# A three-part transformer block on one core: the 512-column matmul streams read their moving operand from two stretches by turns

## The chip, the cores and the metric

The program runs on one core of a Trainium2 chip. The metric is the device time of one execution in microseconds, the median of the runs shown. The profile is of one execution, taken by the hardware profiler.

## What is computed

The reference takes 256 tokens of width 1024 through a first block (an mLSTM mixer beside a windowed attention, attention to a memory, and a product-key expert layer) and then through two more layers, each a mixer and a gated feed-forward net. Two pieces matter here.

The expert layer picks 16 of 16384 experts for each head and token:

```python
u = expert_down[eidx]
a = jax.nn.gelu(jnp.einsum('thkd,td->thk', u, xb), approximate=False)
coef = (g * a.astype(jnp.float32)).astype(xb.dtype)
return jnp.einsum('thk,thkd->td', coef, expert_up[eidx])
```

The kernel gathers nothing. It multiplies all tokens by all of `expert_down`, spreads the gates over the 16384 experts, so that unchosen ones have coefficient zero, and multiplies the 256 x 16384 coefficients by all of `expert_up` (16384 x 1024).

The feed-forward nets have an inner width of 2816; the gated activations (256 x 2816) are multiplied by `ffn_w_down_2` (2816 x 1024).

## The kernel before

**Tiling.** P is 128, T is 256 tokens in TB = 2 blocks of 128, and D is 1024. Products in this kernel are in the type float32r, one matmul instruction for each piece. To keep float32's precision an operand is split: ScalarE rounds it to a high half (`whi`, `hi_u`), VectorE subtracts that from the original for a low half (`wlo`, `lo_u`, `lo_up`). TensorE then does three matmuls for each piece: high by high, high by low, low by high. Some small products stay in plain float32; there each matmul comes as two instructions in the trace.

**The second pass** is the multiplication by `expert_up`. The host packs it as 128 units of 128 experts x 1024 columns, units 128 to 255 of the array `experts`. SP's queue loads a unit into `raw_u`, line 1693 (ScalarE) makes `hi_u` from it, line 2429 (VectorE) `lo_u` or `lo_up`. For each unit `up_half` (lines 1046 to 1058) is called for two token blocks and two halves of 512 columns: the stationary operand is 128 x 128 of the coefficients (`chi`, `clo`), the moving operand is 512 columns of the unit, and the output is a whole PSUM bank of 512 columns that is accumulated over all 128 units. So a unit costs 12 matmuls of 512 columns. The last unit is written out in another order (lines 1077 to 1092): its first half in lines 1081 and 1084, its second half by `up_half` again.

**The down slots** are the feed-forward down products (function `ffn`, `three` at lines 645 to 649 called from line 1230). The host packs `ffn_w_down_2` in 11 slots for each of the two layers; a slot is two blocks of 128 rows x 1024 columns. For each slot there are two halves of 512 columns, two token blocks, two row blocks and three matmuls, 24 in all, with the gated activations (`gh`, `gl`) as the stationary and the slot (`whi`, `wlo`) as the moving operand.

**All other products** in float32r have moving operands of 256 columns or fewer. In the first pass the expert unit is stationary and the normed tokens (`xh`, `xl`) move.

**What sets the order.** Each engine has its own program, written out in order, with semaphores between them. TensorE's order is that of the loops above. A unit or slot is freed for the next one when its first matmul (or, in the slots, the first of the piece after it) has ended.

**Where the operands lie.** SBUF places are assigned by hand. The helper `Area.beside(at, by)` pads so that a tensor begins at a given distance from `HIGH_AT` modulo 128 words. `HIGH_AT` is where `whi` and `hi_u` begin. The stationary operands of the 512-column matmuls (`chi`, `clo`, and `gh`, `gl`) are placed at distance 0, the operands that meet in the 256-column matmuls mostly at a distance of 16 or -16 words. In every matmul before the change the moving operand is one contiguous run of words in each partition.

Of the kernel before, what the change touches and what calls it, by code (L numbers as in the profile page):

```python
# [36 lines left out]
P = 128  # L37
D = 1024
# [13 lines left out]
UNIT = KD * P  # L52
RAW_U = 4
HIGH_U = 3
# [159 lines left out]
def program(nc, t):  # L214
    with ExitStack() as ctx:
# [159 lines left out]
        hi_u = units("hi_u", HIGH_U, UNIT, dt=F32R)  # L375
# [21 lines left out]
        def pair_halves(q):  # L397
            return (chi0[:, :, :], clo0[:, :, :]) if q == 0 else (chi[:, q % 2, :, :], clo[:, q % 2, :, :])
# [198 lines left out]
        def _(pe):  # L597
# [13 lines left out]
            def drained(stage, *which):  # L611

                for i in which:
                    _, b, u = turn(stage, i)
                    pe.wait_ge(bank_drained[b], u + 1)

            def slot(name, i, width=256, k=KD):

                n = SLOT_OF[name] + i
                pe.wait_ge(S("weights_split"), n + 1)  # L620
                return [w.rearrange("p (k n) -> p k n", k=k) for w in (whi[:, n % HIGH, :], wlo[:, n % LOW, :])]
# [93 lines left out]
            banks, of = [], []  # L715
# [3 lines left out]
            for tb in range(TB):  # L719
                pe.wait_ge(S(f"x_loaded{tb}"), 16)  # L720
                for k in range(KD):
                    i, c = k // 2, k % 2
                    mm = pe.transpose(banks[i][:, c * T + tb * P:c * T + (tb + 1) * P], h[:, tb, k * P:(k + 1) * P], ident)
# [4 lines left out]
            for i in range(4):  # L728

                if i < 3:  # L730
                    pe.wait_ge(S("first_low"), i + 1)
                    w = [x.rearrange("p (k n) -> p k n", k=KD) for x in (whi[:, 0, :], wlo[:, 0, :])]
                else:
                    w = slot("in", 0)
# [17 lines left out]
            w = slot("in", 2)  # L752
# [294 lines left out]
            def up_half(c, w, half, tb):  # L1047
                q, j = c // 2, c % 2
                tok = slice(tb * P, (tb + 1) * P)
                c_hi, c_lo = [x[:, j, tok] for x in pair_halves(q)]  # L1050
                out, cs = banks[2 * half + tb][:, :], slice(half * 512, (half + 1) * 512)
                first = pe.matmul(out, c_hi, w[0][:, cs], start=(c == 0), stop=False)  # L1052
                pe.matmul(out, c_hi, w[1][:, cs], start=False, stop=False)  # L1053
                mm = pe.matmul(out, c_lo, w[0][:, cs], start=False, stop=(c == P - 1))  # L1054
                if c == P - 1:
                    cur["b"] = of[2 * half + tb]
                    close(mm)
                return first
# [16 lines left out]
                    unit_done(mm, P + P - 2)  # L1075

            pe.wait_ge(S("unit_high"), P + P)
            hi = hi_u[:, (P + P - 1) % HIGH_U, 0:512]
            for tb in range(TB):
                for x in pair_halves(P // 2 - 1):  # L1080
                    pe.matmul(banks[tb][:, :], x[:, 1, tb * P:(tb + 1) * P], hi, start=False, stop=False)
            last.append(unit(P + P - 1))
            for tb in range(TB):
                mm = pe.matmul(banks[tb][:, :], pair_halves(P // 2 - 1)[0][:, 1, tb * P:(tb + 1) * P], last[1][1][:, 0:512],
                               start=False, stop=True)
                cur["b"] = of[tb]
                close(mm)
# [122 lines left out]
            def ffn(layer, res):  # L1210
                for i in range(1, 22):
                    chunk_T(f"up{layer}", i, f"up{layer}", i, normed[5 + 2 * layer])
                    if i == 1:
                        spread_roots(5 + 2 * layer)
                banks, of = [], []
                for i in range(4):
                    banks.append(open_(res, i))
                    of.append(cur["b"])
                for i in range(11):
                    w = slot(f"down{layer}", i, D, 2)  # L1220
                    pe.wait_ge(S("ffn_gated"), 22 * layer + 2 * i + 2)
                    for half in range(2):
                        for tb in range(TB):
                            if i == 10 and layer == 0 and half + tb == 2:
                                drained(res, 0, 1)
                                for q in range(2):
                                    norm_T(6, h, q)
                            for k in range(2):
                                kk = 2 * i + k
                                mm = three(banks[2 * half + tb][:, :], [x[:, kk, tb * P:(tb + 1) * P] for x in gated_of[layer]],  # L1230
                                           [p[:, k, half * 512:(half + 1) * 512] for p in w], kk == 0, kk == 21)
                            if i == 10:
                                cur["b"] = of[2 * half + tb]
                                close(mm)
                    free_slot()
# [1644 lines left out]
def pack(inp):  # L2880

    g = {k: np.asarray(v) for k, v in inp.items()}
    one = lambda k: g[k].reshape(g[k].shape[1:]) if g[k].shape[0] == 1 else g[k]

    def slots(w):

        out = []
        for a in range(0, w.shape[1], 256):
            piece = w[:, a:a + 256]
            piece = np.pad(piece, ((0, 0), (0, 256 - piece.shape[1])))  # L2890
            out.append(piece.reshape(KD, P, 256).transpose(1, 0, 2).reshape(P, -1))
        return out

    def down(w):

        return [w[i:i + 256].reshape(2, P, D).transpose(1, 0, 2).reshape(P, -1) for i in range(0, w.shape[0], 256)]

    def up(w):

        f = w.shape[1] // 2  # L2900
        return slots(np.concatenate([np.concatenate([w[:, a:a + P], w[:, f + a:f + a + P]], 1) for a in range(0, f, P)], 1))

    w_in = one("w_in")
    zeros = lambda n: np.zeros((D, n), np.float32)

    order = np.concatenate([np.arange(hd * HALF, (hd + 1) * HALF) for c in range(4) for hd in (c, c + 4)])

    gates = [w_in[:, 1536:1540], zeros(28), w_in[:, 1540:1544], zeros(P - 36)]
    w_in = np.concatenate([w_in[:, 0:512]] + gates + [w_in[:, 2056:2184], w_in[:, 1544:2056][:, order],
                           w_in[:, 2184:2312], zeros(P), w_in[:, 512:1536]], 1)  # L2910
    w_out = one("w_out")
    w_out = np.concatenate([w_out[0:512], w_out[512:][order]], 0)
    w_odd = g["odd_w_in_2"][0]
    w_xv = slots(one("w_xv"))

    w_even = g["even_w_in_2"][0]
    w_even = np.concatenate([w_even[:, 0:1024], w_even[:, 1536:3584], w_even[:, 1024:1536]], 1)
    ws = (slots(w_in) + slots(one("w_xk")) + w_xv[0:1] + slots(w_out) + w_xv[1:2] + slots(one("w_xq")) + w_xv[2:4]
          + slots(one("w_xo")) + slots(one("w_pq")) + slots(w_even) + slots(g["even_w_out_2"][0])
          + up(g["ffn_w_up_2"][0]) + down(g["ffn_w_down_2"][0]) + slots(w_odd[:, :256]) + slots(w_odd[:, 3072:]) + slots(w_odd[:, 256:3072])  # L2920
          + slots(g["odd_w_out_2"][0]) + up(g["ffn_w_up_2"][1]) + down(g["ffn_w_down_2"][1]))
    assert len(ws) == N_SLOTS
    cols = np.zeros((P, N_COLS), np.float32)

    def put(name, a):
        cols[:a.shape[0], COLS[name][0]:COLS[name][0] + COLS[name][1]] = a

    chan = lambda a: a.reshape(-1, P).T
    for name, a in [("g_mix", g["g_mix"][0]), ("g_cross", g["g_cross"][0]), ("g_mem", g["g_mem"][0]),
                    ("g_ffn", g["g_ffn"][0]), ("mix0", g["mix_norm_g_2"][0]), ("mix1", g["mix_norm_g_2"][1]),  # L2930
                    ("ffn0", g["ffn_norm_g_2"][0]), ("g_final", g["g_final"]), ("ffn1", g["ffn_norm_g_2"][1]), ("conv_b", g["conv_b"][0]),
                    ("cb0", g["ffn_conv_b_2"][0]), ("cb1", g["ffn_conv_b_2"][1])]:
        put(name, chan(a))
    for name, a in [("conv_w", g["conv_w"][0]), ("cw0", g["ffn_conv_w_2"][0]), ("cw1", g["ffn_conv_w_2"][1])]:
        put(name, a.reshape(a.shape[0], -1, P).transpose(2, 1, 0).reshape(P, -1))
    put("b_i", g["b_igate"].reshape(4, 1))
    put("b_f", g["b_fgate"].reshape(4, 1))
    put("sb_q", np.tile(g["sb_q_gain_2"][0], 2)[:, None])
    put("sb_k", np.tile(g["sb_k_gain_2"][0], 2)[:, None])
    rows = np.concatenate([g["g_mhead"][0], g["sinks"][0], g["ret_out_gain_2"][0], g["gla_out_gain_2"][0], g["g_final"]])  # L2940
    down_units = g["expert_down"][0].reshape(P, P, KD, P).transpose(0, 3, 2, 1).reshape(P, P, UNIT)
    experts = np.concatenate([down_units, g["expert_up"][0].reshape(P, P, UNIT)], 0)
    return {
        "x": g["x"][0], "mem": g["mem"][0], "weights": np.stack(ws), "cols": cols, "rows": rows,
        "const": constants(),
        "keysT": np.stack([g["sub_keys1"][0].T, g["sub_keys2"][0].T], 1),
        "experts": experts,
        "walpha": np.concatenate([g["gla_w_alpha_2"][0], g["gla_b_alpha_2"]], 0),
    }
# [20 lines left out]
```

## Time and profile before

| | |
|---|---|
| runs | 1656.46, 1658.44, 1660.88 us; median 1658.44 us |
| the profiled execution | 1657.3 us |
| its span (first to last instruction) | 1655.1 us |
| TensorE (PE) busy | 1640.6 us, 99% of the span |
| its weight loads (PEld) busy | 1534.4 us, 93% |
| VectorE (DVE), ScalarE (ACT), GpSimd (POOL) busy | 1256.8, 964.8, 243.7 us |
| DMA | 323.41 MB, mean 195 GB/s |
| granted TensorE clock, mean | 0.999 of full speed |

How to read it: a matmul's duration in the trace runs from the start of its reading to a modelled end, and consecutive matmuls overlap. The mean duration of a group is therefore more than what a matmul costs; the cost is the distance from one start to the next, here called the pitch. Two starts that lie far apart, with the number of matmuls between them, give it.

### The profile page before, as it was taken

Reading aid. Unit: us, or ns where it says so; the run is one execution under the profiler, and the core shown is the slowest. Engines: PE = TensorE matmul, PEld = TensorE weight load, DVE = VectorE, ACT = ScalarE, POOL = GpSimd, SP = SyncE. Lnnn points to the kernel's source line nnn. Section 1 sums busy time; section 2 is a strip of 40 time slices with the busy share of each in tenths; the row PEclk is TensorE's granted clock in tenths of the full one; section 3 lists DMA queues with packets and bytes.
Section 4 is the critical chain, followed back from the end, with each engine's and each line's share of the span. In section 5 each row is a group of like instructions: output and inputs, shape, how many; then the busy total and the mean of one; then the engine's idle time right before and its main releaser. Section 6 shows DMA issues by size and latency. Waiting matters only on the chain.

```text
span 1655.1 us, 30353 instructions
## 1 busy us (share of the span) xinstructions
PE 1640.6 (99%) x11922; PEld 1534.4 (93%) x11922; DVE 1256.8 (76%) x1946; ACT 964.8 (58%) x1244; POOL 243.7 (15%) x333
## 2 busy tenths in 40 slices
PE   8999999999999999999999999999999999999999
PEld 8999999999999999988888887999999888899997
DVE  6875467999999777767677676887888565779974
ACT  7786565545555777645545555786545357565542
POOL 0000000003757777301010010000000000100000
PEclk9999999999999999999999999999999999999999
DMA  8445344776555566777777776633555544345553
GB/s 307 153 154 178 108 176 142 233 235 218 185 180 191 192 204 204 269 244 241 243 239 242 242 242 219 229 138 137 182 194 185 185 174 151 124 161 204 200 190 116
DMA packets 73806, 323.41 MB, mean 195 GB/s; under 512 B 8664, under 2 KB 9048, under 8 KB 55745
## 3 DMA queue, kind: packets, MB, share of 16 engines
q1 hardware_dynamic: 58736, 285.18, 50.9%
q0 software_dynamic: 5568, 19.38, 3.8%
q10 hardware_dynamic: 9360, 16.92, 2.7%
q8 instruction: 95, 1.56, 0.4%
q14 instruction: 47, 0.38, 0.1%
HBM read 303.62 MB, written 17.83 MB: 194 GB/s over the span
## 4 chain that ended last, share of the span: by engine, by line
PE 87%; DVE 10%; ACT 1%; DMA 1%; issue 1%; ACTq 0%; SPq 0%; DVEq 0%
PE bank L647 15%; PE bank L649 15%; PE bank L648 15%; PE bank L1052 7%; PE bank L1054 7%; PE bank L1053 7%; PE bank L984 4%; PE bank L988 4%; PE bank L987 4%; DVE lo_u L2429 3%; DVE oh L2442 2%; PE bank L996 1%; DVE pos L2326 1%; PE bank L634 1%; DMA aside<-a_out 1%; DVE top L2320 1%
## 5 line engine op out<-in xcount | busy, mean ns | idle before, releaser
L1693 ACT ACTIVATE hi_u<-raw_u 128x1024 fp32r<-128x1024 f32 x256 | 272.0, 1062 | 251.4 <-PE bank L1052 159.9
L2043 DVE TENSOR_TENSOR wlo<-raw,whi 128x2048 fp32r<-128x2048 f32 (+1 forms) x142 | 314.8, 2217 | 98.7 <-PE bank L647 85.7
L1456 ACT ACTIVATE whi<-raw 128x2048 fp32r<-128x2048 f32 x137 | 263.1, 1920 | 75.8 <-PE bank L647 70.9
L984 PE MATMUL bank<-xh,hi_u 128*128 128x256 f32 x1024 | 290.3, 284 | 2.5 <-DVE lo_u L2429 2.0
L987 PE MATMUL bank<-xl,hi_u 128*128 128x256 f32 x1024 | 285.0, 278 | 0.0
L988 PE MATMUL bank<-xh,lo_u 128*128 128x256 f32 x1024 | 284.9, 278 | 0.0
L2429 DVE TENSOR_TENSOR lo_u<-raw_u,hi_u 128x1024 fp32r<-128x1024 f32 x192 | 238.2, 1240 | 42.2 <-PE bank L984 32.2
L647 PE MATMUL bank<-nh,whi 128*128 128x256 f32 x904 | 253.3, 280 | 0.2 <-DVE wlo L2043 0.2
L648 PE MATMUL bank<-nl,whi 128*128 128x256 f32 x904 | 251.9, 279 | 0.0
L649 PE MATMUL bank<-nh,wlo 128*128 128x256 f32 x904 | 251.9, 279 | 0.0
L1052 PE MATMUL bank<-hi_u,chi 128*128 128x512 f32 x510 | 198.6, 389 | 0.1
L1054 PE MATMUL bank<-hi_u,clo 128*128 128x512 f32 x510 | 198.4, 389 | 0.0
L984 PEld LDWEIGHTS bank<-xh,hi_u 128*128 128x128 f32 x1024 | 192.5, 188 | 5.8 <-issue 2.8
L988 PEld LDWEIGHTS bank<-xh,lo_u 128*128 128x128 f32 x1024 | 193.2, 189 | 0.0
L987 PEld LDWEIGHTS bank<-xl,hi_u 128*128 128x128 f32 x1024 | 193.0, 188 | 0.0
L648 PEld LDWEIGHTS bank<-nl,whi 128*128 128x128 f32 x904 | 171.6, 190 | 0.0
L647 PEld LDWEIGHTS bank<-nh,whi 128*128 128x128 f32 x904 | 169.9, 188 | 0.7 <-DVE wlo L2043 0.4
L649 PEld LDWEIGHTS bank<-nh,wlo 128*128 128x128 f32 x904 | 169.7, 188 | 0.0
L560 POOL TENSOR_SCALAR oh<-kept,sel 128x128 f32<-128x128 f32 x172 | 135.3, 802 | 211.1 <-ACT sel L1758 164.0
L2429 DVE TENSOR_TENSOR lo_up<-raw_u,hi_u 128x1024 fp32r<-128x1024 f32 x64 | 78.4, 1225 | 93.5 <-PE bank L1052 93.5
L647 PE MATMUL bank<-whi,nh 128*128 128x256 f32 x408 | 115.1, 282 | 2.2 <-DVE nl L2024 2.1
L1054 PEld LDWEIGHTS bank<-hi_u,clo 128*128 128x128 f32 x510 | 95.7, 188 | 20.0
(452 smaller groups left out, 3466.8 us busy)
## 6 DMA issues: line engine op xcount, KB each, us to landing
raw<-in_weights SPq DMA_DIRECT2D x138, 1024.0 KB, 4.8
raw_u<-in_experts SPq DMA_DIRECT2D x256, 512.0 KB, 4.1
aside<-a_out ACTq DMA_DIRECT2D x64, 256.0 KB, 3.1
a_in<-aside POOLq DMA_DIRECT2D x64, 256.0 KB, 3.7
const<-in_const SPq DMA_DIRECT2D x1, 1409.0 KB, 9.1
const<-in_const POOLq DMA_DIRECT2D x1, 1409.0 KB, 9.2
h<-in_x SPq DMA_DIRECT2D x2, 512.0 KB, 4.7
raw<-in_weights SPq DMA_DIRECT2D x2, 512.0 KB, 7.3
```

The source lines that it names most:

```text
L647: freeing(pe.matmul(out, lhs[0], rhs[0], start=first, stop=False, skip_group_check=skip))
L648: pe.matmul(out, lhs[0], rhs[1], start=False, stop=False, skip_group_check=skip)
L649: return pe.matmul(out, lhs[1], rhs[0], start=False, stop=last, skip_group_check=skip)
L984: mm = pe.matmul(out, w[0][:, kp], xh[:, k, :], start=(k == 0), stop=False)
L987: pe.matmul(out, w[0][:, kp], xl[:, k, :], start=False, stop=False)
L988: mm = pe.matmul(out, w[1][:, kp], xh[:, k, :], start=False, stop=(k == KD - 1))
L1052: first = pe.matmul(out, c_hi, w[0][:, cs], start=(c == 0), stop=False)
L1054: mm = pe.matmul(out, c_lo, w[0][:, cs], start=False, stop=(c == P - 1))
L1456: a(A(whi[:, n % HIGH, :], raw[:, n % RAW, :], ACT.Copy), S("weights_hi"))
L1693: a(A(hi_u[:, u % HIGH_U, :], raw_u[:, u % RAW_U, :], ACT.Copy), S("unit_high"))
L2043: v(V.tensor_tensor(wlo[:, n % LOW, place], raw[:, n % RAW, place], whi[:, n % HIGH, place].bitcast(F32), ALU.subtract), S("weights_split" ...
L2429: v(V.tensor_tensor(low_unit(u), raw_u[:, u % RAW_U, :], hi_u[:, u % HIGH_U, :].bitcast(F32), ALU.subtract), S("unit_split"))
```

## The change

The host stores every block of 512 columns of `expert_up` and of the down weights with its 256 even columns first and its 256 odd ones behind. The moving operand of each 512-column matmul is then read by a pattern that undoes this: column 0 of the first stretch, column 0 of the second (256 words, 1024 bytes, further on), column 1 of the first, and so on. The array sees the same values in the same order as before, and the output columns keep their places. The number and order of the instructions on every engine, the DMA transfers, the semaphores and the places of all tensors stay the same; the rounding and subtracting of ScalarE and VectorE go over the same words in the order in which they are stored.

```diff
+            def by_turns(x):
+                return x.rearrange("p (b a) -> p a b", b=2)
...
             def up_half(c, w, half, tb):
...
-                out, cs = banks[2 * half + tb][:, :], slice(half * 512, (half + 1) * 512)
-                first = pe.matmul(out, c_hi, w[0][:, cs], start=(c == 0), stop=False)
-                pe.matmul(out, c_hi, w[1][:, cs], start=False, stop=False)
-                mm = pe.matmul(out, c_lo, w[0][:, cs], start=False, stop=(c == P - 1))
+                out = banks[2 * half + tb][:, :]
+                w_hi, w_lo = [by_turns(x[:, half * 512:(half + 1) * 512]) for x in w]
+                first = pe.matmul(out, c_hi, w_hi, start=(c == 0), stop=False)
+                pe.matmul(out, c_hi, w_lo, start=False, stop=False)
+                mm = pe.matmul(out, c_lo, w_hi, start=False, stop=(c == P - 1))
...
-            hi = hi_u[:, (P + P - 1) % HIGH_U, 0:512]
+            hi = by_turns(hi_u[:, (P + P - 1) % HIGH_U, 0:512])
...
-                mm = pe.matmul(banks[tb][:, :], pair_halves(P // 2 - 1)[0][:, 1, tb * P:(tb + 1) * P], last[1][1][:, 0:512],
+                mm = pe.matmul(banks[tb][:, :], pair_halves(P // 2 - 1)[0][:, 1, tb * P:(tb + 1) * P], by_turns(last[1][1][:, 0:512]),
...
-                                           [p[:, k, half * 512:(half + 1) * 512] for p in w], kk == 0, kk == 21)
+                                           [by_turns(p[:, k, half * 512:(half + 1) * 512]) for p in w], kk == 0, kk == 21)
...
+    def even_first(w, n):
+        return w.reshape(w.shape[:-1] + (w.shape[-1] // n, n // 2, 2)).swapaxes(-1, -2).reshape(w.shape)
...
-        return [w[i:i + 256].reshape(2, P, D).transpose(1, 0, 2).reshape(P, -1) for i in range(0, w.shape[0], 256)]
+        return [even_first(w[i:i + 256].reshape(2, P, D).transpose(1, 0, 2), 512).reshape(P, -1) for i in range(0, w.shape[0], 256)]
...
-    experts = np.concatenate([down_units, g["expert_up"][0].reshape(P, P, UNIT)], 0)
+    experts = np.concatenate([down_units, even_first(g["expert_up"][0].reshape(P, P, UNIT), 512)], 0)
```

## Rows read from the trace of the kernel before

**Rows 1.** The page: head, busy share of PE, granted clock in 40 slices.
```profile
span 1655.1 us, 30353 instructions
...
PE 1640.6 (99%) x11922; PEld 1534.4 (93%) x11922; DVE 1256.8 (76%) x1946; ACT 964.8 (58%) x1244; POOL 243.7 (15%) x333
...
PEclk9999999999999999999999999999999999999999
```

**Rows 2.** All waits of PE: for whom, us in total, times, longest.
```profile
PE bank L714 <- DMA kept<-in_const: 3.2, 1, 3.2
PE bank L647 <- DVE nl L2024: 2.1, 3, 1.0
PE bank L984 <- DVE lo_u L2429: 2.0, 6, 0.6
PE bank L647 <- DVE wlo L2104: 1.7, 1, 1.7
PE bank L723 <- DMA h<-in_x: 1.2, 1, 1.2
PE bank L647 <- DVE wlo L2043: 0.2, 1, 0.2
```

**Rows 3.** PE busy time in stretches; (x) counts instructions; the columns are named first.
```profile
core 0: us, PE busy (x) PEld busy (x) DVE busy (x) ACT busy (x) POOL busy (x), PEclk, DMA share, GB/s
...
700.00:900.00 200.00, 200.00 (x884) 165.62 (x883) 141.41 (x148) 101.72 (x111) 19.91 (x37) 1.00 0.76 241
...
1100.00:1300.00 200.00, 200.00 (x1642) 195.76 (x1643) 163.25 (x228) 113.54 (x134) 0.00 (x0) 1.00 0.49 174
```

**Rows 4.** Groups of PE instructions by form: the 512-column matmuls and two 256-column ones.
```profile
line engine op names shapes xcount | busy us, mean ns | idle before us <-releasers
L984 PE MATMUL bank<-xh,hi_u 128*128 128x256 f32 x1024 | 290.3, 284 | 2.5 <-DVE lo_u L2429 2.0
...
L1052 PE MATMUL bank<-hi_u,chi 128*128 128x512 f32 x510 | 198.6, 389 | 0.1
L1054 PE MATMUL bank<-hi_u,clo 128*128 128x512 f32 x510 | 198.4, 389 | 0.0
...
L1053 PE MATMUL bank<-lo_u,chi 128*128 128x512 f32 x256 | 99.6, 389 | 0.0
L1053 PE MATMUL bank<-lo_up,chi 128*128 128x512 f32 x254 | 98.8, 389 | 0.0
...
L647 PE MATMUL bank<-whi,gh 128*128 128x512 f32 x176 | 68.8, 391 | 0.0
L649 PE MATMUL bank<-whi,gl 128*128 128x512 f32 x176 | 68.5, 389 | 0.0
L648 PE MATMUL bank<-wlo,gh 128*128 128x512 f32 x176 | 68.5, 389 | 0.0
```

**Rows 5.** Instructions that read chi: line 1052, and the last unit's lines.
```profile
L1052 PE MATMUL bank<-hi_u,chi x510: 389/389/476, 683.8 to 1032.5; 128*128 128x512 f32 x170
...
L1081 PE MATMUL bank<-hi_u,chi x2: 389/389/389, 1028.0 to 1028.4; 128*128 128x512 f32 x2
...
L1084 PE MATMUL bank<-lo_up,chi x2: 389/389/389, 1028.9 to 1029.1; 128*128 128x512 f32 x2
```

**Rows 6.** Timeline of PE, second pass: first and last of 151 rows.
```profile
start us, us, engine line op out<-in xcount [idle before <-releaser]
859.78 0.39 PE L1054 MATMUL bank<-hi_u,clo 128*128 128x512 f32 x1
...
893.78 0.39 PE L1054 MATMUL bank<-hi_u,clo 128*128 128x512 f32 x1
```

**Rows 7.** Timeline of PE, 256 columns at 1510 us: first and last of 144 rows.
```profile
1509.74 0.28 PE L649 MATMUL bank<-nh,wlo 128*128 128x256 f32 x1
...
1525.94 0.28 PE L648 MATMUL bank<-nl,whi 128*128 128x256 f32 x1
```

**Rows 8.** Timeline of PE, 256 columns at 1210 us: first and last of 138 rows.
```profile
1209.79 0.28 PE L648 MATMUL bank<-nl,whi 128*128 128x256 f32 x1
...
1225.93 0.28 PE L647 MATMUL bank<-nh,whi 128*128 128x256 f32 x1
```

**Rows 9.** Line 940: plain float32 matmuls, 256 columns, each in two instructions.
```profile
L940 PE MATMUL bank<-xT,vx x32: 379/379/454, 188.8 to 195.5; 128*128 128x256 f32 x32
```

**Rows 10.** Plain float32, 512 columns: line 1315 in the tile view, then in PE's timeline.
```profile
L1315 PE MATMUL bank<-la,const x8: 592/592/593, 1376.9 to 1379.9; 128*128 128x512 f32 x8
...
1377.35 3.17 PE L1315 MATMUL bank<-la,const 128*128 128x512 f32 x7
```

**Rows 11.** Line 1693, ACT rounding the units: what its idle time waited for.
```profile
L1693 ACT ACTIVATE hi_u<-raw_u x256: 1057/1062/1067, 263.9 to 1025.4; 128x1024 fp32r<-128x1024 f32 x128
  PE bank L1052: 159.9, 121
  PE bank L984: 67.3, 53
  DMA raw_u<-in_experts: 3.9, 3
```

**Rows 12.** The page: DMA rate in GB/s in 40 slices.
```profile
GB/s 307 153 154 178 108 176 142 233 235 218 185 180 191 192 204 204 269 244 241 243 239 242 242 242 219 229 138 137 182 194 185 185 174 151 124 161 204 200 190 116
```

## The prediction

> **What bounds the kernel now.** I read the page first: PE is busy for 1640.6 of 1655.1 us, at the full granted clock (2.4 GHz, the upper level) in all 40 slices [rows 1]. The list of PE's waits has six lines that together make 10.4 us [rows 2], and in the stretches of 200 us that lie inside the second pass (700 to 900) PE has no idle time at all [rows 3]. So the kernel is a queue of matmuls, and its time is the sum of their pitches. No other engine, queue or semaphore has a say as long as it keeps up.
>
> Next, how many matmuls does the change touch? In the second pass lines 1052 and 1054 have 510 each and line 1053 has 256 + 254 = 510 [rows 4]; the last unit adds 4 at line 1081 and 2 at line 1084, of which the rows show 2 + 2 on `chi`; the other two read `clo` [rows 5]. That is 1530 + 6 = 1536 = 12 x 128. The down slots have 3 x 176 = 528 [rows 4]. Together **2064 matmuls of 512 columns**, and nothing else changes.
>
> What does one cost? Its mean duration is 389 ns [rows 4], but durations overlap. From 859.78 to 893.78 us there are 151 rows, so 150 pitches: 34.00 / 150 = **226.7 ns** [rows 6]. 884 instructions in 200 us give 226.2 for a longer stretch [rows 3]. 512 columns at one a cycle of 2.4 GHz would be 213.3 ns, so 13.3 ns are lost in each. The 256-column streams show the same: 143 pitches in 16.20 us are 113.3 ns [rows 7] where 106.7 would do, a loss of 6.7. Half the columns, half the loss: 226.7 and 113.3 are both 17 cycles for 16 columns. So the loss goes with the columns read, not with the instruction. Elsewhere the same form is dearer: 137 pitches in 16.14 us are 117.8 ns [rows 8], which is something that a 256-column stream can meet besides.
>
> Plain float32 shows no loss of this kind. Line 940 starts 32 instructions of 256 columns between 188.8 and 195.5 us, 216 ns each [rows 9]; line 1315 starts seven of 512 columns, (3.17 - 0.592) / 6 = 430 ns each [rows 10]. Those are two cycles a column (213.3 and 426.7) plus some 3 ns for the instruction. So the loss of 1 in 17 appears where a new 4-byte word is wanted each cycle, and is absent at half that rate. That looks like a reader of SBUF that is just saturated at a word per cycle, and it is the key to what follows.
>
> **The change, part by part.** The host's reordering costs no device time: the same bytes in the same 512 KB and 1 MB transfers. ScalarE and VectorE read and write the same contiguous words; zero, and even if they needed longer, ScalarE waits 159.9 us for line 1052 in the second pass [rows 11]. The order in which values enter the array and leave for PSUM is the same, so neither the array nor the bank is asked for anything new. The weight loads are the same. What is left is the price of the reading pattern: each next word now lies 1024 bytes from the one before it, instead of next to it. No row of this trace has such a moving operand, so I bound it.
>
> Below: the best that can come is that the loss vanishes. A stream of 512 array cycles without it is line 940's, 216 ns [rows 9]. That gives 226.7 - 216 = 10.7 ns, x 2064 = 22.1 us less. Above: if the saturated reader gets two neighbouring words (8 bytes) in one turn, and now needs a turn for each word, each column costs two cycles instead of one. The nearest rows for that rate are those of line 1315, 592 - 389 = 203 ns more [rows 4, 10], x 2064 = 419 us. But line 1315 reads at half rate with a reader that has room, while here the reader would stay saturated. If its loss doubles too, the pitch is 2 x 226.7 = 453.3, and the addition 226.7 x 2064 = 467.9 us. If the loss stays at 13.3 ns for the same number of words, the pitch is 426.7 + 13.3 = 440.0, and the addition 213.3 x 2064 = **440.3 us**. I take this one, between the two. Four cycles a column, where a turn brings 16 bytes of which one word is used, is possible and not held up by a row; I leave it out of the range at 3 in 100.
>
> Which end do I believe? The last argument for the upper one is the loss itself. A reader with spare turns would not lose a cycle in 17, as the plain float32 rows lose none. A reader without spare turns can't give twice as many different places in the same time. So the likeliest case is slower, and much: 1657.3 + 440.3 = **2097.6 us** for the profiled execution. The profiled execution stands 1.1 us below the median of 1658.4, less than the term's uncertainty, so I leave it. Within this case the time lies between 1657.3 + 419 = 2076 and 1657.3 + 467.9 = 2125. The waits of rows 2 don't grow: a slower PE leaves the others more time. The second pass now lies between 684 and 1032 us [rows 5], 1536 x 226.7 = 348 us; it would take 676.
>
> The Trainium skill bears on this, on the page "Advanced Engine Details and Errata", section "SBUF Cachelines": SBUF has 16-byte lines, accesses that follow each other in one line run at full rate, and at least two hits in a line are needed to hide the access. It speaks against this change, since every read by turns is in another line than the one before; it gives no size. No row before the change has such a pattern, so the trace neither agrees nor disagrees yet.
>
> **The rivals.**
>
> *The loss goes away (faster).* The stretches could lie so that while one word is fetched the next can be opened elsewhere; then the cycle in 17 is not a full port but the cost of walking through one place, and alternating hides it. For it: both kinds of stream lose exactly in proportion to columns, which a fixed step at every 64 bytes would do as well as a full port; and the dearer 256-column stretches [rows 8] show that streams can get in each other's way by their place. Against it: two words from different places in each two cycles are at best as cheap as two adjacent ones. The time is 1657.3 - 22.1 = 1635.2 us. It decides if the pitch falls below 226. Then nothing else becomes the bound: ScalarE has its idle time [rows 11], it waited for loads only 3.9 us, and the DMA moves 240 GB/s in this stage where 5% more is wanted, with slices of 269 and 307 elsewhere [rows 12].
>
> The Trainium skill, page "TensorE: Matmul & The Clock Gate", section "Back-to-back issue gap", has N / 2.4 + 2.5 ns for a warm matmul, 215.8 ns at 512 columns. This trace disagrees for float32r, with 226.7 [rows 6]; by that rule the sum would be 2064 x 10.9 = 22.5 us less, if the change lifts what stands between.
>
> *Nothing happens.* The reader may open 64 or more bytes of each stretch and hold both, so that the alternating costs and saves nothing. Then each stretch has its own steps, as many as before: 1657 us. For it: a pattern of two dimensions is ordinary to the address generator. This is also where the case belongs that the pattern is not what limits, and the loss lies behind the reader.
>
> *The stream meets the weight load (slower, a little).* Words 1024 bytes apart have the same place modulo 128 words, and the pattern now moves through these places at half its former speed. The next weights are loaded meanwhile, from an operand at distance 0. If the two get into step, the extra of rows 8 over rows 7, 117.8 - 113.3 = 4.5 ns for 256 columns, would come twice in 512: 9 ns x 2064 = 18.6 us, 1676 us. It decides only if the pattern itself is free.
>
> **How the numbers follow.** A word per turn, 1657.3 + 440.3: 0.45. Four cycles: 0.03. In step with the weight load: 0.07. Loss gone: 0.26. Nothing: 0.19. Slower is 0.55, within 0.3% (5 us, what a measurement of this kernel can tell from no change) 0.19, faster 0.26. The time is that of the first case. Cases of both signs hold weight, so a range that leaves out no more than 2 in 10 must begin at the faster one, 1633, and reach over the upper bound, 2130; between them lies all but the 3 in 100. The likeliest case's own range is 2070 to 2130.
>
> **What would show it.** The pitch of lines 1057 to 1059 of the changed kernel, from starts far apart: 427 to 453 ns for my case, 216 for the loss gone, 227 for nothing, 236 for the weight load. The down slots must show the same pitch as the second pass, since they share only the pattern; if they don't, it is the place of the operands and not the pattern. The 256-column streams must keep 113 to 118 ns. ScalarE's idle time behind the second pass must grow by about the 328 us that this stage gets longer. My prediction is wrong if the pitch of the 512-column streams is under 300 ns; then the reader was not saturated by turns, and the argument from the plain float32 rows falls.

## The result, and the profile after

| | before | changed |
|---|---|---|
| median of the runs | 1658.59 us (4 runs) | 1641.74 us (4 runs: 1637.3 to 1642.51) |
| the profiled execution | 1657.3 us | 1642.51 us |
| its span | 1655.1 us | 1640.2 us |

The ratio is 0.9893, with a 95% interval of 0.9871 to 0.9915: the changed kernel is faster by 1.1%, 16.9 us. I had forecast 2097.6 us.

The page of the changed kernel, as [rows 1, 12] before:

```profile
span 1640.2 us, 30353 instructions
...
PE 1624.2 (99%) x11922; PEld 1542.7 (94%) x11922; DVE 1256.5 (77%) x1946; ACT 965.6 (59%) x1244; POOL 244.1 (15%) x333
...
GB/s 310 155 150 185 104 183 136 226 229 218 183 184 189 194 206 202 261 259 254 252 255 254 252 254 251 196 129 139 197 181 184 201 181 128 129 180 197 190 179 129
```

The waits of PE, as [rows 2] (for whom, us in total, times, longest):

```profile
PE bank L719 <- DMA kept<-in_const: 3.2, 1, 3.2
PE bank L652 <- DVE nl L2030: 2.3, 3, 1.1
PE bank L652 <- DVE wlo L2110: 2.3, 1, 2.3
PE bank L989 <- DVE lo_u L2435: 2.0, 7, 0.6
PE bank L728 <- DMA h<-in_x: 1.2, 2, 0.8
PE bank L652 <- DVE wlo L2049: 1.2, 3, 0.5
```

PE is the bound as before: 1624.2 of 1640.2 us busy, waits of 12.2 us instead of 10.4. What became shorter are the 512-column matmuls. These are their groups, as [rows 4] (busy us and mean ns behind the count):

```profile
L989 PE MATMUL bank<-xh,hi_u 128*128 128x256 f32 x1024 | 291.1, 284 | 2.3 <-DVE lo_u L2435 2.0
...
L1058 PE MATMUL bank<-hi_u,chi 128*128 128x512 f32 x510 | 193.6, 380 | 0.0
L1060 PE MATMUL bank<-hi_u,clo 128*128 128x512 f32 x510 | 193.3, 379 | 0.0
...
L1059 PE MATMUL bank<-lo_u,chi 128*128 128x512 f32 x256 | 97.0, 379 | 0.0
```

A mean of 379 to 380 ns where there were 389, while the 256-column matmul of the first line keeps its 284. The pitch is read from starts far apart, as in [rows 6]. In the second pass these are the first and the last of 141 rows:

```profile
849.69 0.38 PE L1058 MATMUL bank<-hi_u,chi 128*128 128x512 f32 x1
...
879.91 0.38 PE L1060 MATMUL bank<-hi_u,clo 128*128 128x512 f32 x1
```

30.22 us over 140 pitches are **215.9 ns**, where there were 226.7. In the down slots the first and the last of 104 rows:

```profile
1611.73 0.38 PE L653 MATMUL bank<-wlo,gh 128*128 128x512 f32 x1
...
1633.96 0.38 PE L654 MATMUL bank<-whi,gl 128*128 128x512 f32 x1
```

22.23 us over 103 pitches are 215.8 ns. So all 2064 streams lost their 13.3 ns but for about 2.5: reading by turns from two stretches 1024 bytes apart is not dearer than reading in order, it is cheaper. The Trainium skill ("TensorE: Matmul & The Clock Gate", "Back-to-back issue gap") gives N / 2.4 + 2.5 ns as the gap of a single warm matmul by itself, 215.8 at 512 columns. The contiguous streams did not keep it; these do. The some 131 ns that the section gives for each matmul in a sustained stream of 512 columns appear in no run here, where 215.8 is the least.

**Where 5 us of the gain are.** 2064 x 10.8 = 22.3 us, but the spans differ by 14.9 and the medians by 16.9. The 256-column streams are untouched and yet dearer in this execution. I took the distances between all neighbouring starts of 256-column matmuls, from 105 to 125 ns: some 8550 in each trace. They have two levels and hardly anything between them, 113.35 and 117.85 ns, those of [rows 7] and [rows 8]. Before the change 47% of them were at the dear level (mean 115.48 ns), in the changed kernel's profile 64% (mean 116.20): 8550 x 0.72 = 6.2 us. With the 1.8 us of longer waits that makes 22.3 - 6.2 - 1.8 = 14.3 us, against 14.9. This is the account of two single executions, not of the medians. One stretch of the last up products shows the level. The changed kernel's PE between 1500 and 1550 us ((x) counts instructions):

```profile
core 0: us, PE busy (x), PEclk, DMA share, GB/s
...
1500.00:1550.00 50.00, 50.00 (x427) 1.00 0.51 183
```

427 matmuls in 50 us are 117 ns each; before, this stage ran at 113.3 [rows 7]. Whether the change causes this is a question for the experiments.

ScalarE's idle time behind line 1058 (line 1052 before) is 142.5 us where it was 159.9 [rows 11]: the cover is thinner and still there.

### The profile page after: what moved, and what is told of

Its sections match the earlier page's. It is cut to its first block, busy times and chain, and to the rows that moved or that the text cites. A ratio compares the mean times of both kernels' runs of the same rounds, so it can differ in the third digit from the quotient of the medians.

```text
span 1640.2 us, 30353 instructions
## 1 busy us (share of the span) xinstructions
PE 1624.2 (99%) x11922; PEld 1542.7 (94%) x11922; DVE 1256.5 (77%) x1946; ACT 965.6 (59%) x1244; POOL 244.1 (15%) x333
## 4 chain that ended last, share of the span: by engine, by line
PE 86%; DVE 10%; ACT 1%; DMA 1%; issue 1%; ACTq 0%; SPq 0%; DVEq 0%
PE bank L652 15%; PE bank L654 15%; PE bank L653 15%; PE bank L1058 7%; PE bank L1060 7%; PE bank L1059 7%; PE bank L989 5%; PE bank L992 4%; PE bank L993 4%; DVE lo_u L2435 3%; DVE oh L2448 1%; PE bank L1001 1%; DVE wlo L2049 1%; DVE pos L2332 1%; DMA aside<-a_out 1%
## 5 line engine op out<-in xcount | busy, mean ns | idle before, releaser
L1699 ACT ACTIVATE hi_u<-raw_u 128x1024 fp32r<-128x1024 f32 x256 | 271.6, 1061 | 234.5 <-PE bank L1058 142.5
L1058 PE MATMUL bank<-hi_u,chi 128*128 128x512 f32 x510 | 193.6, 380 | 0.0
L1060 PE MATMUL bank<-hi_u,clo 128*128 128x512 f32 x510 | 193.3, 379 | 0.0
L653 PE MATMUL bank<-wlo,nh 128*128 128x256 f32 x408 | 113.6, 278 | 0.0
```

The costliest lines, as they stand in the source:

```text
L653: pe.matmul(out, lhs[0], rhs[1], start=False, stop=False, skip_group_check=skip)
L1058: first = pe.matmul(out, c_hi, w_hi, start=(c == 0), stop=False)
L1060: mm = pe.matmul(out, c_lo, w_hi, start=False, stop=(c == P - 1))
L1699: a(A(hi_u[:, u % HIGH_U, :], raw_u[:, u % RAW_U, :], ACT.Copy), S("unit_high"))
```

## Experiments: which order of words is cheap

The first question is why my argument failed: what does the reader of the moving operand take cheaply, and what not? Seven kernels differ from the changed one in two places only, the pattern in `by_turns` and the host's order that fits it, so that the array always gets the same values in the same order. A diff shows the pattern; the second pass and the down slots use it. Each of the seven was run once, at a granted clock of 0.997 of full speed or more, and so were first_turns and place_before further below. What they are compared by is the pitch.

Three theories were held against each other at first. W: the cycle in 17 is lost by walking along one contiguous run, and alternating between far places avoids it. F: neighbouring words are fetched together and everything else costs a turn for each word (that of my prediction). L: the stream loses where it overtakes the weight load.

**step2**, one run, each next word 8 bytes on:

```diff
-                return x.rearrange("p (b a) -> p a b", b=2)
+                return x.rearrange("p (a b) -> p b a", b=2)
```

> The 512-column streams read one run of words with a step of two (8 bytes apart): storage words 0, 2, 4, ... and then 1, 3, 5, ... Theory W (the cycle in 17 is lost where a stream walks along one contiguous run, and goes when each next word comes from another place far off): no alternating here, the pitch stays at or above 226.7 ns. Theory F (the reader fetches neighbouring words together, and a word that is not beside the last costs a turn): 427 ns or more. Theory L (the stream loses where it overtakes the weight load, which runs through the same places at half its speed): the stream now passes through the places twice as fast and meets it more often, over 227 and up to 240 ns. If the mere absence of neighbours is what helps, 216 ns.

Measured: 2120.0 us, where the kernel before took 1652.6 on the same chip. PE's timeline, first and last of 134 rows:

```profile
899.37 0.64 PE L1058 MATMUL bank<-hi_u,chi 128*128 128x512 f32 x1
...
959.67 0.63 PE L1059 MATMUL bank<-lo_u,chi 128*128 128x512 f32 x1
```

60.30 us over 133 pitches are **453.4 ns**, exactly twice 226.7. This is the price that I had worked out as my upper bound, but for another order of words. L, which gave 240 at most, falls here.

**pairs**, two neighbours from each stretch by turns:

```diff
-                return x.rearrange("p (b a) -> p a b", b=2)
+                return x.rearrange("p (a b c) -> p b a c", b=128, c=2)
```

> The 512-column streams take two neighbouring words (8 bytes) from each of the two stretches, 1024 bytes apart, by turns. Theory W: if only the alternating between places counts, 216 ns as with single words; if every neighbour costs its share, half the loss, 221 ns. Theory L: the stream moves through the places at half speed as by single turns, 216 ns. A pitch of 227 would say that single words must alternate.

Measured: 1878.9 us. First and last of 119 rows:

```profile
899.80 0.51 PE L1060 MATMUL bank<-hi_u,clo 128*128 128x512 f32 x1
...
939.92 0.51 PE L1058 MATMUL bank<-hi_u,chi 128*128 128x512 f32 x1
```

40.12 us over 118 pitches are **340.0 ns**, 1.5 times 226.7 (333 to 334 in the down slots). W (216 or 221) and L (216) both miss: more neighbours than in the changed kernel, and dearer by 124 ns. F had no number on record here. Its pairs would be fetched in one turn each, and so be no dearer than single words by turns. It falls with this and the result itself: here, neighbours that follow each other don't help, they hurt.

**near**, by turns between words 64 bytes apart in blocks of 32:

```diff
-                return x.rearrange("p (b a) -> p a b", b=2)
+                return x.rearrange("p (a b c) -> p a c b", b=2, c=16)
```

> The 512-column streams alternate between words 64 bytes apart inside blocks of 32 words (16 from the front half, 16 from the back half of a block), so the stream as a whole moves forward as fast as a contiguous one. Theory W with distance unimportant: 216 ns. Theory L (the speed through the places counts): 226.7 ns, as a contiguous stream. Between them: the distance of 64 bytes is too small for the alternating to help.

Measured: 1629.3 us. First and last of 140 rows:

```profile
849.82 0.38 PE L1060 MATMUL bank<-hi_u,clo 128*128 128x512 f32 x1
...
879.82 0.38 PE L1058 MATMUL bank<-hi_u,chi 128*128 128x512 f32 x1
```

30.00 us over 139 pitches are 215.8 ns. The distance doesn't matter down to 64 bytes, nor does the speed at which the stream as a whole moves through the places: L's forecast of 226.7 falls a second time.

What do the cheap patterns share that pairs and step2 lack? Take the even and the odd columns of the stream apart. By turns, the even columns are the words 0, 1, 2, 3 ... of one stretch, and the odd ones those of the other. In a contiguous stream the even columns are the words 0, 2, 4, ..., 8 bytes apart; in step2 they are 16 bytes apart; in pairs they go back and forth between the stretches. This is theory D: **even and odd columns are read as two streams, and each pays by its own steps.** Its rival B: consecutive columns must come from places at least 64 bytes apart. Four kernels tell them apart.

**lines16**, words 16 bytes apart by turns in blocks of 8:

```diff
-                return x.rearrange("p (b a) -> p a b", b=2)
+                return x.rearrange("p (a b c) -> p a c b", b=2, c=4)
```

> The 512-column streams alternate between words 16 bytes apart inside blocks of 8 words: 0, 4, 1, 5, 2, 6, 3, 7, then the next block. Theory D (the even and the odd columns of a stream are read as two streams of their own, each cheapest when its own next word is the next 4 bytes, a cycle in 17 dearer when it is 8 bytes on, and twice as dear at 16 bytes): each of the two takes four neighbouring words and then jumps 20 bytes once: 216 ns. Theory B (consecutive columns must come from places at least 64 bytes apart, as all fast patterns so far did): over 227 ns, up to 453.

Measured: 1632.3 us (the kernel before: 1656.2). First and last of 141 rows:

```profile
849.67 0.38 PE L1060 MATMUL bank<-hi_u,clo 128*128 128x512 f32 x1
...
879.88 0.38 PE L1059 MATMUL bank<-lo_up,chi 128*128 128x512 f32 x1
```

30.21 / 140 = 215.8 ns. B falls, D holds.

**inline**, the two middle words of every four swapped:

```diff
-                return x.rearrange("p (b a) -> p a b", b=2)
+                return x.rearrange("p (a b c) -> p a c b", b=2, c=2)
```

> The 512-column streams swap the two middle words of every four: 0, 2, 1, 3, 4, 6, 5, 7, ... Theory D: the even columns read 0, 1, 4, 5, 8, 9, ..., two neighbouring words and a jump of 12 bytes, two hits in each 16 bytes as a contiguous stream has: 227 ns if 16 bytes are what is fetched at once, 216 if 8 bytes are. Theory B: all consecutive words are within 16 bytes, so at least 227 ns, and like a step of two, 453, if only direct neighbours are fetched together.

Measured: 1658.2 us. First and last of 134 rows:

```profile
849.78 0.39 PE L1060 MATMUL bank<-hi_u,clo 128*128 128x512 f32 x1
...
879.92 0.39 PE L1058 MATMUL bank<-hi_u,chi 128*128 128x512 f32 x1
```

30.14 / 133 = 226.6 ns, as contiguous. Direct neighbours are not needed for that price. Each of the two streams has two words in every 16 bytes here, as in a contiguous stream, though they stand next to each other instead of 8 bytes apart. So it is the count in 16 bytes that sets the price, and not the step. D had left two values open, 216 if 8 bytes are fetched at once and 227 if 16 are: it is 16. Pieces of 32 bytes are out by lines16, where each stream has four words in every 32 bytes, as in a contiguous one, and pays 215.8.

**four**, four stretches by turns:

```diff
-                return x.rearrange("p (b a) -> p a b", b=2)
+                return x.rearrange("p (a b) -> p b a", b=128)
```

> The 512-column streams take their words from four stretches of 128 words (512 bytes apart) by turns. Theory D: the even columns alternate between the first and the third stretch, the odd ones between the second and the fourth, so neither finds its next word beside the last: 340 ns or more. Theory B: every consecutive pair is far apart, 216 ns.

Measured: 1763.5 us. First and last of 142 rows:

```profile
849.82 0.45 PE L1059 MATMUL bank<-lo_u,chi 128*128 128x512 f32 x1
...
889.77 0.45 PE L1059 MATMUL bank<-lo_u,chi 128*128 128x512 f32 x1
```

39.95 / 141 = 283.3 ns, 1.25 times 226.7 (273 in the down slots). Every column is far from the one before it, and it is dearer all the same: B falls again. D has the sign right and the size wrong, 283 and not 340 or more.

**quads**, four neighbours from each stretch by turns:

```diff
-                return x.rearrange("p (b a) -> p a b", b=2)
+                return x.rearrange("p (a b c) -> p b a c", b=64, c=4)
```

> The 512-column streams take four neighbouring words (16 bytes) from each of two stretches, 1024 bytes apart, by turns. Theory D with 16 bytes fetched at once: each of the two readers has two hits in every 16 bytes, as in a contiguous stream, and no less than that: 227 ns. If the far jump itself costs something, it lies between 227 and the 340 of pairs. Theory B: three of four steps are between neighbours, at least 227 ns.

Measured: 1703.8 us. First and last of 162 rows:

```profile
849.70 0.42 PE L1060 MATMUL bank<-hi_u,clo 128*128 128x512 f32 x1
...
889.95 0.41 PE L1059 MATMUL bank<-lo_u,chi 128*128 128x512 f32 x1
```

40.25 / 161 = 250.0 ns, between the ends that the text gave, 227 and 340.

Together, in the order of price:

| order of words | words of the even columns | in each 16 bytes before it leaves them | pitch, ns |
|---|---|---|---|
| by turns, 16, 64 or 1024 bytes apart | 0 1 2 3 | 4 | 215.8 |
| contiguous | 0 2, 4 6 | 2 | 226.7 |
| inline | 0 1, 4 5 | 2 | 226.6 |
| quads | 0 2, back and forth | 2, then the other stretch | 250.0 |
| four | 0, back and forth | 1, then the other stretch | 283.3 |
| pairs | 0, back and forth | 1, then the other stretch | 340.0 |
| step2 | 0, 4, 8 | 1 | 453.4 |

Read as two streams, the patterns that only move forward fall into place: four words out of 16 bytes cost 215.8 ns, two cost 226.7, one costs 453.4. Counted as openings of a new 16-byte piece by either stream, step2 has 512 and contiguous and inline have 256. 453.4 / 512 and 226.7 / 256 are both 0.886 ns an opening. By turns there are 128 openings, an estimated 113 ns, less than the 213.3 that 512 columns take at one a cycle, so there the columns would be the limit. This is worked out from the pitches, and no run was made to test it.

Could one reader do without the split into two streams, if it held two 16-byte pieces at a time? Against that stands pairs: the same two runs as in the changed kernel, each piece with all four words used within eight columns. Only which columns go to which run differs, and it costs 340.0 instead of 215.8. That speaks for D, but D is not more than the simplest reading, for it doesn't give the sizes of the patterns that go back and forth. quads has 256 openings too and costs 250.0 (single distances of 246 or 254), not 226.7. pairs and four lie under the 453.4 of a new opening for each word, as if part of what was read were still at hand, and they cost 7 and 10 ns less in the down slots than in the second pass, so something besides the pattern has a say in them. The runs leave this open.

The Trainium skill says ("Advanced Engine Details and Errata", "SBUF Cachelines") that accesses should fall in one 16-byte line, with at least two hits in it. Taken for consecutive columns, as I took it, the runs contradict it: in the cheapest pattern no column is in the line of the one before. Taken for each of the two streams of D, it fits: with one hit (step2) the time is twice that with two (contiguous). That four hits are cheaper than two, 215.8 against 226.7, it doesn't say.

**place_before**: is the weight load in it at all? The kernel before, contiguous, with the stationary operands of the down slots 64 words further on:

```diff
-        for layer_, by in ((0, 0), (1, 0)):
+        for layer_, by in ((0, 64), (1, 64)):
```

> The kernel before, contiguous streams, with the stationary operands of the down slots 64 words further on, at the far side of the period of 128 words; the second pass is left alone. Theory L (the 13.3 ns are lost where the stream meets the weight load): the down slots' pitch changes, 216 to 222 ns or over 230. Theory D (the loss belongs to the stream's own reading): 226.7 ns as before.

Measured: 1661.9 us (the kernel before: 1657.1). The down slots, first and last of 90 rows:

```profile
1309.68 0.39 PE L649 MATMUL bank<-whi,gl 128*128 128x512 f32 x1
...
1329.85 0.39 PE L648 MATMUL bank<-wlo,gh 128*128 128x512 f32 x1
```

20.17 / 89 = 226.6 ns, unchanged. The loss of the contiguous streams is their own.

## Experiments: the missing 5 us, and the other streams

**after_again**: the changed kernel once more, four runs, beside seven new runs of the kernel before on one chip.

> The change itself once more, on this chip. The 512-column streams at 215.8 ns give 2064 x 10.8 = 22.4 us; the medians on record differ by 16.9 us. Theory N (the missing 5 us are in the 256-column streams, which stay at 113.3 or 117.8 ns for a whole stretch, as they happen to enter it, and had more of the dear ones in the changed kernel's executions): the profile here has another share of dear stretches, and the difference to the kernel before moves within 14 to 28 us. Theory C (the change itself puts the 256-column streams into the dear state): the same share as in the first profile of the change, a mean of 116.1 to 116.5 ns, and about 17 us again.

Measured: 1635.37 us against 1657.13, ratio 0.9868 (0.9830 to 0.9905), 21.8 us. The same stretch of the same program as above:

```profile
1500.00:1550.00 50.00, 50.00 (x444) 1.00 0.57 194
```

444 instructions where the first profile had 427. Over the whole trace 49% of the 256-column distances are at the dear level (mean 115.58 ns) instead of 64%. Other kernels with the same 256-column matmuls had 34% (near) to 59% (place_before). So the level belongs to the execution and not to the change: theory N. It could also be what spreads the runs of the kernel before from 1652.3 to 1662.3 us, for all 8550 at one level or at the other are 8550 x 4.5 = 38 us apart; those runs have no trace that would show it.

**first_turns**: the first pass reads its tokens by turns too, from stretches 512 bytes apart, and ScalarE's GELU copy puts the tokens back in order.

```diff
-                    mm = pe.matmul(out, w[0][:, kp], xh[:, k, :], start=(k == 0), stop=False)
+                    x_hi, x_lo = by_turns(xh[:, k, :]), by_turns(xl[:, k, :])
+                    mm = pe.matmul(out, w[0][:, kp], x_hi, start=(k == 0), stop=False)
...
-                drain(A(a_out[:, :], bank[:, :], ACT.Gelu), "A", q)
+                drain(A(a_out[:, :].rearrange("p (u b a) -> p u b a", u=2, b=2), bank[:, :].rearrange("p (u a b) -> p u b a", u=2, b=2), ACT.Gelu), "A", q)
```

> The change, and the first pass too reads its moving tokens by turns, from stretches of 128 words (512 bytes apart); the products come out with the tokens in that order and the GELU copy puts them back. 3072 matmuls of 256 columns cost 113.3 or 117.8 ns each now. Theory W: about 109 ns (106.7 + 2.5), so 3072 x (116.0 - 109.2) = 21 us less than the change, 1621 us. Theory L: the weight load fills the whole of a 256-column stream and the two walk in step at a distance of 16 words: no meeting, the same 109, or a standing conflict and over 118. If the weight load of 128 columns is what bounds a 256-column matmul, it ends at 110 to 112.

Measured: 1625.7 us, beside 1652.6 for the kernel before. PE in a stretch inside the first pass:

```profile
550.00:600.00 50.00, 50.00 (x448) 1.00 0.64 213
```

448 instructions in these 50 us, where the changed kernel has 435. The first-pass distances are 111 or 112 ns, and the dear level is gone from them. That is not the 109 of theory W; it is the 110 to 112 that the text gave for a bound by the weight load, and the short matmuls of 128 columns have 108 to 112 too. That the weight load is this bound is not shown: no run changed it.

**all_turns**: by turns wherever it was easy. Beside the first pass these are the 2400 matmuls with moving weights (stored by the host in that order) and the 2112 up products, whose banks VectorE reads back in order:

```diff
-                         lambda w, src, k: [p[:, k, :] for p in w]) for tb in range(TB)]
+                         lambda w, src, k: [by_turns(p[:, k, :]) for p in w]) for tb in range(TB)]
...
-                    v(V.tensor_tensor(upad[:, s_, 2:T + 2], full(up, m)[:, 0:T], spread[:, :], ALU.mult))
+                    v(V.tensor_tensor(halves(upad[:, s_, 2:T + 2]), back(full(up, m)[:, 0:T]), halves(spread[:, :]), ALU.mult))
```

> The change, and by turns too: the first pass (3072 matmuls of 256 columns), the up products (2112) and the products whose weights move (2400). In first_turns the 256-column matmuls so treated cost 111.6 to 112.2 ns and showed one level only. Theory D: the same here, 7584 x (115.8 - 112.0) = 29 us less than the change, near 1612 us, and ScalarE and VectorE, which read the up banks with a step of two words, keep up. If the strided reads of the banks cost them time that PE waits for, it shows as waits for gated or upad, and up to 44 x 2 x 0.1 us.

Measured: **1613.63 us** (1612.94 to 1614.77) against 1657.13 for the kernel before, ratio 0.9733 (0.9703 to 0.9764), and 21.7 us under the change itself on the same chip. The page:

```profile
span 1612.5 us, 30353 instructions
...
PE 1593.8 (99%) x11922; PEld 1510.1 (94%) x11922; DVE 1255.7 (78%) x1946; ACT 964.2 (60%) x1244; POOL 243.4 (15%) x333
```

PE's timeline at the last up products, first and last of 146 rows:

```profile
1479.75 0.28 PE L653 MATMUL bank<-nl,whi 128*128 128x256 f32 x1
...
1495.94 0.28 PE L654 MATMUL bank<-nh,wlo 128*128 128x256 f32 x1
```

16.19 us over 145 pitches are 111.7 ns. The distances of up to 130 ns from a 256-column matmul to the next start sum to 959.3 us, 988.7 in after_again: 29.4 us, as expected. But PE is idle for 1612.5 - 1593.8 = 18.7 us instead of 14.9, and the longer distances between starts add 9 us in all. PE's listed waits show 3.1 of these (13.9 us for 10.8, with VectorE's `lo_u` up from 1.6 to 3.2): a faster PE begins to catch up with VectorE in the first pass. The rest is spread over short stalls that no run told apart. Together they take back 8 of the 29 us: the spans differ by 1633.6 - 1612.5 = 21.1. The runs of this kernel lie within 1.8 us, those of the change within 7.9: with the dear level went most of the scatter. 8% of the 256-column distances are still at that level, all of them in streams that were left contiguous.

## Why the prediction was wrong, point by point

**What bounds the kernel** was right: 2064 streams, a pitch that is the whole cost, and no other engine that matters. The gain of the rival "the loss goes away" was worked out as 22.1 us from line 940's pitch; the streams gave 22.3. That rival had 0.26. Its number came out and its reason did not: it let the alternating between places hide the cost, and four alternates between far places at every column and costs 283.3 ns. What I held against it, that two words from different places "are at best as cheap as two adjacent ones", is what the 215.8 contradict.

**The step that failed** is "if the saturated reader gets two neighbouring words (8 bytes) in one turn, and now needs a turn for each word, each column costs two cycles instead of one". I had read the loss of 1 in 17 as a full reader, and concluded that it must live on neighbours. The measured terms: no loss by turns (215.8 ns, forecast 440), and 340 ns when pairs of neighbours were read. The first half of the inference may stand: the contiguous stream pays the same 0.886 ns for each opening as step2, which would leave no turns to spare. The second half was a guess at which words come together, with no row behind it: not columns j and j + 1, but the words of every second column. The upper bound of 453.3 ns is what step2 costs, a stream whose every second column lies 16 bytes on. That the two agree is luck in part: the bound was worked out for another order of words.

**The argument from plain float32** ("no loss at half the rate, so saturated") was not a test of the order of words at all. It left open both what the loss came from and what would raise it. I gave the slow case 0.45 on it, when the proportion to the columns, which I named under the rival, spoke for every theory alike.

**Covers and neighbours**: ScalarE's and VectorE's work was free, the DMA rate went up from 240 to 255 GB/s in the second pass without a wait, and the down slots have the second pass's pitch, all as said. The rival of the weight load asked for 236 ns and is out by the 215.9; that the contiguous loss comes from the weight load is out by place_before, near and step2. "The 256-column streams must keep 113 to 118 ns" held, but I hadn't seen that they are at one of two levels for a whole stretch, and that this moves the kernel too: from 34% to 64% at the dear level, the ends of what the traces show, is 8550 x 0.30 x 4.5 = some 11 us, half of what the change gives. (The 512-column lines of the second pass are 1058 to 1060 in the changed kernel, not 1057 to 1059.)

## What to carry to other kernels

A float32r stream of 512 columns costs 226.7 ns when its words lie in order and 215.8 when even and odd columns come from two runs (16, 64 or 1024 bytes apart, all the same); the host can store weights so for nothing, and for activations the copy out of PSUM can undo the order. Each column's word should lie beside that of the column two before it, so that every second column finds four words in 16 bytes; reading one run with a step of two words doubles the cost. And where a bound is argued from a pattern that no row of the trace shows, measure that pattern alone first, for two guesses from the same rows lay 460 us apart here.

## What the runs showed of the hardware that I had not expected

- Reading prices go by every second column, as far as the nine orders tried show it: 215.8, 226.7 and 453.4 ns for 512 columns with four, two and one of its words in each 16 bytes; 250.0, 283.3 and 340.0 for patterns that go back and forth.
- 256-column float32r matmuls with contiguous moving operands run at 113.35 or 117.85 ns, for tens to hundreds in a row, differently in each execution of one program (34% to 64% at the dear level over eleven traces). Read by turns they have one level, 111.7 ns. What chooses the level was not tried.
- Reading a bank with a step of two words costs VectorE and ScalarE nothing: the two tensor operations on the up banks take 424 ns in all_turns and in after_again, the GELU copy 597 and 598 ns.
